# Gated-conv and pooling decoder layer on 8 cores: the opening, the weight-sum buffers and the last tile reordered

**Profiler page.** One profiled execution on the slowest core, in us unless ns is written; L12 is line 12 of the kernel. 1 busy time (PEld: TensorE's weight loads), 2 busy tenths in 40 slices (PEclk: granted clock), 3 DMA queues, 4 the chain that ended last, 5 costly groups with the idle time before them and its releaser, 6 DMA issues.

```text
span 961.7 us, 15645 instructions; the slowest of 8 cores (952.4 to 961.7 us)
## 1 busy us (share of the span) xinstructions
PE 937.6 (97%) x5158; PEld 461.9 (48%) x5158; DVE 641.4 (67%) x1017; ACT 354.7 (37%) x707; POOL 52.4 (5%) x99
## 2 busy tenths in 40 slices
PE   7899999999899999999999999999999999999996
PEld 5654444444354555545544444444444545544443
DVE  3578877884377777778736655670778877662687
ACT  3444332222334444333334544412023666731032
POOL 2300000010000001000000000000000000000000
PEclk8899999999899999999999999999999999999999
DMA  9999998879777866885525757274496842444683
GB/s 180 211 243 183 195 177 160 190 128 179 142 172 169 181 167 149 162 181 121 121 44 136 185 136 125 72 256 154 148 274 130 172 97 57 154 154 130 192 293 129
DMA packets 70687, 155.13 MB, mean 161 GB/s; under 512 B 22480, under 2 KB 41168, under 8 KB 68304
## 3 DMA queue, kind: packets, MB, share of 16 engines
q0 software_dynamic: 13104, 57.15, 36.1%
q1 hardware_dynamic: 56064, 92.49, 31.2%
q10 hardware_dynamic: 1440, 4.49, 1.2%
HBM read 173.11 MB, written 33.69 MB: 215 GB/s over the span
## 4 chain that ended last, share of the span: by engine, by line
PE 90%; DMA 5%; issue 2%; DVE 1%; ACT 1%; POOL 0%; DVEq 0%; ACTq 0%; SPq 0%; POOLq 0%
PE PS L144 89%; DMA wd_d<-AR 2%; DMA AR<-x_p 2%; DMA AR<-w_o 1%; DMA AR<-w_a 1%; ACT AR L161 1%; DVE AR L164 1%; PE PS L148 1%; DVE AR L174 0%; POOL AR L129 0%; ACT WPG L161 0%; DVE AR L169 0%; DVE STAT L552 0%; DVEq L229 0%; ACT STAT L161 0%
## 5 line engine op out<-in xcount | busy, mean ns | idle before, releaser
L144 PE MATMUL PS<-AR 128*128 128x512 bf16 (+1 forms) x4920 | 914.9, 348 | 6.9 <-DMA AR<-w_o 6.0
L144 PEld LDWEIGHTS PS<-AR 128*128 128x128 bf16 x4920 | 443.5, 99 | 467.9 <-issue 13.2
L164 DVE TENSOR_TENSOR AR<-AR 128x512 bf16<-128x512 f32 (+13 forms) x353 | 265.1, 781 | 53.5 <-ACT AR L161 35.0
L164 DVE TENSOR_TENSOR AR<-PS,AR 128x512 f32<-128x512 f32 (+1 forms) x235 | 145.0, 642 | 129.4 <-PE PS L144 93.5
L161 ACT ACTIVATE AR<-PS 128x512 f32<-128x512 f32 (+2 forms) x217 | 126.8, 606 | 252.1 <-PE PS L144 226.6
L161 ACT ACTIVATE AR<-AR 128x1024 bf16<-128x1024 f32 (+4 forms) x123 | 93.6, 767 | 148.4 <-DVE AR L164 121.9
L161 ACT ACTIVATE AR<-PS,CS 128x512 f32<-128x512 f32 (+1 forms) x80 | 48.9, 621 | 77.0 <-PE PS L144 65.0
L174 DVE SCALAR_TENSOR_TENSOR AR<-AR,CS 128x512 f32<-128x512 f32 (+1 forms) x80 | 53.7, 671 | 32.5 <-ACT AR L161 15.0
L161 ACT ACTIVATE AR<-AR,CS 128x512 f32<-128x512 f32 (+1 forms) x40 | 26.3, 658 | 90.1 <-DVE AR L164 74.1
L174 DVE SCALAR_TENSOR_TENSOR AR<-AR,STAT 128x1024 bf16<-128x1024 f32 (+2 forms) x35 | 43.8, 1253 | 4.2 <-DVE STAT L450 1.2
L450 DVE RECIPROCAL STAT<-STAT 128x1 f32<-128x1 f32 x34 | 5.4, 159 | 51.4 <-ACT STAT L161 51.4
(11 more groups left out here) (45 smaller groups left out, 131.0 us busy)
## 6 DMA issues: line engine op xcount, KB each, us to landing
AR<-wd_d SPq DMA_DIRECT2D x56, 512.0 KB, 5.2
AR<-x_p SPq DMA_DIRECT2D x32, 512.0 KB, 8.7
AR<-w_up POOLq DMA_DIRECT2D x16, 1024.0 KB, 9.6
wd_d<-AR SPq DMA_DIRECT2D x16, 896.0 KB, 9.6
AR<-w_m POOLq DMA_DIRECT2D x16, 768.0 KB, 11.7
x_d<-AR SPq DMA_DIRECT2D x17, 512.0 KB, 3.3
AR<-x_d SPq DMA_DIRECT2D x17, 512.0 KB, 8.0
AR<-w_dn POOLq DMA_DIRECT2D x16, 512.0 KB, 8.6
```

What stands on the lines that cost most here:

```text
L144: return self.add("pe", lambda e: e.matmul(out, lhsT, rhs, start=start, stop=stop, skip_group_check=skip), reads=[lhsT, rhs], writes=[out] ...
L164: return self.add(eng, lambda e: e.tensor_tensor(out, in0, in1, op), reads=[in0, in1], writes=[out], name=name)
```

**Timings so far.**

| from the profile before | |
|---|---|
| span of the eight cores, us | 953.7, 961.4, 952.6, 961.5, 961.7, 952.4, 961.7, 953.3 |
| busy share (core 6) | TensorE 97%, VectorE 67%, ScalarE 37%, GpSimd 5% |
| TensorE busy, granted clock, DMA share, 10 to 20 us | 6.95 us, 0.66, 1.06 |
| the same, 20 to 30 us | 10.00 us, 1.00, 1.05 |
| the same, 30 to 40 us | 6.75 us, 0.83, 0.83 |
| the same, 40 to 50 us | 9.47 us, 0.83, 1.05 |
| moved in the first four stretches of 10 us | 193, 165, 248, 150 GB/s |
| TensorE waits for w_o, core 6 / core 1 / core 0 | 6.0 / 5.3 / 1.6 us |
| TensorE runs unbroken from, core 6 / core 0 | 47.62 / 45.80 us |
| weight-sum store, issue to landing, median | 9.6 us |

**Task.**

```python
h  = rmsnorm(x, g_pre_mix); p = h @ w_in          # xv | b | c | u | two gates
z  = c * xv                                       # "conv block": columns xv, c, b
ya = (b * causal_dwconv3(z)) @ w_out_conv
yb = pool_scale * grouplinear(trailing_mean(u) - u)
merged = sigmoid(g1 + b1) * ya + sigmoid(g2 + b2) * yb
x  = x + rmsnorm(merged @ w_o, g_post_mix)
f  = square(relu(rmsnorm(x, g_pre_mlp) @ w_up)) @ w_down
y  = x + rmsnorm(f, g_post_mlp)
# also out: the last 2 rows of z and the last 15 rows of u
```

**Patch.** The first eight x tiles are requested at once, and weight chunks no longer wait for the first x tile. The opening takes blocks 0 and 1 in turn, token tile by token tile (`h_mm`), with PSUM banks kept aside while a block is unfinished (`held`), and runs the elementwise part (`h_ew`) when a block is full. `Arena` counts a weight-sum buffer as taken for two more steps (`hold`), a late w_o weighs 12 and a late sum buffer 2, there are 220 trials, and the last three sums of the first group move to other steps. At the end, the scaling of tile 14 and its addition come before the evictions, and the last tile's statistic comes before a multiplication.

```diff
 class Arena:
-    TRIALS = 160
+    TRIALS = 220
...
-            f, l, lead = first[key], last[key], need.get("lead")
+            f, l, lead = first[key], last[key] + need.get("hold", 0), need.get("lead")
...
         def bank():
-            b = min(range(8), key=lambda i: bank_used[i])
+            b = min((i for i in range(8) if i not in held), key=lambda i: bank_used[i])
...
+        def h_mm(j, tg, c, subs):
+            bk = hb.setdefault((j, tg), [])
+            while len(bk) <= c:
+                bk.append(bank())
+                held.add(bk[-1])
+            if subs is None:
+                a_mm(j, tg, bk, None, (c,))
+            else:
+                for s_ in subs:
+                    a_mm(j, tg, bk, (s_ * 128, s_ * 128 + 128), (c,))
+
+        def h_ew(j, tg, mid=()):
+            held.difference_update(hb[j, tg])
+            a_ew(j, tg, hb.pop((j, tg)), mid)
+
         def head():
...
             warm(22)
             x_norm(0)
-            for i in range(3):
-                x_norm(i + 1, "act" if i == 2 else "dve")
-                x_tr(i)
-            bk = (bank(), bank(), bank())
-            a_mm(0, 0, bk, (0, 128), (0,))
...
-            a_ew(0, 0, bk)
-        step(a_keys(0, 0), head)
+            x_norm(1)
+            x_tr(0)
+            h_mm(0, 0, 0, (0,))
+            x_tr(1)
+            h_mm(0, 0, 1, (0,))
+            x_norm(2, "act")
+            h_mm(0, 0, 0, (1,))
+            h_mm(0, 0, 1, (1,))
+            h_mm(0, 0, 2, (0, 1))
+            x_tr(2)
+            x_norm(3)
+            for c in range(3):
+                h_mm(0, 0, c, (2,))
             x_tr(3)
+            h_mm(1, 0, 0, (0, 1, 2))
+            x_norm(4, "act")
+            for c in range(3):
+                h_mm(0, 0, c, (3,))
+            x_tr(4)
+            h_mm(1, 0, 0, (3,))
+            h_mm(1, 0, 1, (0, 1, 2, 3))
+            x_norm(5)
+            h_ew(0, 0, [lambda: x_tr(5)])
+        step(a_keys(0, 0) + a_keys(0, 1), head)
 
         def head2():
-            bk = (bank(), bank(), bank())
-            a_mm(1, 0, bk)
-            x_norm(4, "act")
-            a_ew(1, 0, bk)
-            x_norm(5)
-        step(a_keys(0, 1), head2)
+            h_mm(1, 0, 2, (0, 1, 2, 3))
+            x_norm(6, "act")
+            h_ew(1, 0, [lambda: x_tr(6)])
+            for s_ in range(2):
+                for c in range(3):
+                    h_mm(0, 1, c, (s_,))
+            x_norm(7)
+        step(a_keys(0, 0) + a_keys(0, 1), head2)
 
         def head3():
...
+            for c in range(3):
+                h_mm(0, 1, c, (2,))
+            x_tr(7)
+            h_mm(2, 0, 0, None)
+            for c in range(3):
+                h_mm(0, 1, c, (3,))
+            h_ew(0, 1)
+            h_mm(2, 0, 1, None)
+            h_mm(2, 0, 2, None)
+            h_ew(2, 0)
+        step(a_keys(0, 0) + a_keys(0, 2), head3)
+        a_unit(1, 1)
         a_unit(2, 1)
...
-            loads[("o", nh)] = dict(n=8192, lead=7)
+            loads[("o", nh)] = dict(n=8192, lead=5, cost=12)
...
-            P.tt("dve", c[:, 0:512], c[:, 0:512], GPO[:, 0:512], ALU.mult, name="gp0")
             sa = ps[0][0]
             P.stt("dve", s0, sa, 1.0 / D, s0, ALU.mult, ALU.add, name="s1e")
+            P.tt("dve", c[:, 0:512], c[:, 0:512], GPO[:, 0:512], ALU.mult, name="gp0")
...
+                        if fin2 == 14:
+                            down_scale(half, fin2)
+                            down_add(half, fin2, "pool")
                         for t, b in done:
...
-        u_list = [n0 + 1 + 2 * c for c in range(9)] + [n0 + 24, n0 + 32] + [n1 + 2 + 4 * c for c in range(5)]
+        u_list = [n0 + 1 + 2 * c for c in range(8)] + [n0 + 22, n0 + 28, n0 + 35] + [n1 + 2 + 4 * c for c in range(5)]
...
-            loads[("st", c)] = dict(n=9216, early=n0 - 4, lead=4)
+            loads[("st", c)] = dict(n=9216, early=n0 - 4, lead=4, hold=2, cost=2)
...
-        for i in range(4):
+        for i in range(8):
             load_x(i)
...
                 deps = ()
-                if key == ("a", 0, 0, 0):
-                    deps = [xload[0]]
-                elif key == ("a", 0, 3, 0):
-                    deps = [xload[5]]
+                if key == ("a", 0, 3, 0):
+                    deps = [xload[7]]
                 issue(key, deps)
-                if key == ("a", 0, 2, 2):
-                    for i in range(4, 8):
-                        load_x(i, [wl[("a", 0, 1, 0)]] if i == 4 else ())
```

More of the change, by code:

```diff
@@ L421, in build_program @@
         bank_used = [0] * 8
+        held = set()
         def touch(b):
@@ L639, in warm @@
                      signal=(i == n - 1))
+        hb = {}
+        def h_mm(j, tg, c, subs):
[11 more added lines that the diff above has]
+            a_ew(j, tg, hb.pop((j, tg)), mid)
         def head():
@@ L645, in head @@
             x_norm(0)
-            for i in range(3):
-                x_norm(i + 1, "act" if i == 2 else "dve")
-                x_tr(i)
-            bk = (bank(), bank(), bank())
-            a_mm(0, 0, bk, (0, 128), (0,))
-            a_mm(0, 0, bk, (128, 256), (0,))
-            a_mm(0, 0, bk, (256, 384), (0,))
-            a_mm(0, 0, bk, (0, 128), (1,))
-            x_tr(3)
[L655 to L658, removed]
@@ L659, in head @@
-            a_ew(0, 0, bk)
-        step(a_keys(0, 0), head)
-        def head2():
-            bk = (bank(), bank(), bank())
-            a_mm(1, 0, bk)
-            x_norm(4, "act")
-            a_ew(1, 0, bk)
-            x_norm(5)
-        step(a_keys(0, 1), head2)
-        def head3():
[L671 to L689, removed]
+            x_norm(1)
[3 more added lines that the diff above has]
+            h_mm(0, 0, 1, (0,))
@@ L1256, in fn @@
                             tail_lo(15)
[L1257 to L1262, removed]
+                        if fin2 is not None and fin2 != 14:
+                            down_fin(half, fin2)
                     step(w, fn)
```

**Forecast.** TensorE, busy 97% of the span, was taken to set the time, with gains only where it idles or is throttled. Opening 5.5, w_o 8 and end 0.5 sum to 14 us: 962.8 to about 949, 8 in 10 within 943 to 955.

**After the run.** The kernel needs nearly the same time, 0.38% less.

The changed kernel takes 960.07 us (median of ten executions), the kernel before beside it 963.29 us: ratio 0.9962, 95% interval 0.9952 to 0.9973. That is 3.2 us less, where 14 were forecast. Some executions, of either kernel, ran with one die at a visibly lower clock and much longer; the ratios here leave them out.

A forecast was written before the change was run, and what follows sets the result against it.

The forecast's parts named there:

- The opening: Start of the kernel, slowest core: the point reached at 47.62 us should come near 42 us, 5 to 6 us less.
- 8.5 were forecast: Behind the opening, slowest core: 8 us less from the w_o wait and its lower clock, 0.5 at the end.
- the two-block order: In the opening: leaves about 18 us of work ahead of the eighth x tile, estimated at 32 to 34 us.
- The forecast's worst case: Opening and loads: shared queues delay first x tiles, TensorE stutters, another load is late; about 967 us; slower given 0.04.
- The w_o wait: TensorE's 6.0 us wait for w_o, released by a store: removed, with about 2 us of lower clock behind it.
- The end: The 1.25 us ahead of the last statistics loses perhaps half a microsecond.

**Why the prediction was wrong.**

**Main cause.** The change moves two things against each other. It takes away a wait of 5 to 7 us for w_o in four of eight cores, and it makes the opening, counted to the transposition of the ninth x tile, about 3 us longer. In the profiled executions, on the slowest core before (core 6), 961.7 us were 68.5 us of opening and 893.2 us behind it; on the slowest core after (core 5), 959.1 us are 73.2 and 885.9. The part behind the opening fell by 7.3 us, where 8.5 were forecast, and the opening rose by 4.7 us, where 5.5 less were forecast: the opening is what kept the gain small. With the old opening put back, the kernel took 957.4 us beside 962.4 us of the kernel before on that chip, 5 us less; the whole change, with the new opening, gained only 3.2 us (963.29 to 960.07). With one move in TensorE's order in the new opening (block 2's 24 matmuls ahead of the transposition of tile 6, the seventh) the kernel went from 959.9 to 957.5 us. So the order of TensorE's work is how the opening lost.

**The opening: forecast 5 to 6 us less, measured 3 us more in the mean.** This is the step that failed: that the two-block order, with 18 us of work ahead of the last tile, only waits for that tile. The prediction counted the work ahead of the eighth x tile (18 us), put that tile's arrival at 32 to 34 us, and let TensorE run freely from there, so that a point then reached at 47.6 us should come near 42 us. The tile came even earlier, by 26.35 us on the slowest core, yet TensorE transposed it only at 45.6 us there and at 42 to 44 us on the others. TensorE takes its work in the order in which it was written, and there it waited three times for weight chunks (5.1 us on the slowest core, up to 18.97 us), 1.5 us while VectorE moved a transposed tile and took a reciprocal, and 3.3 us for the norm of tile 6, whose reciprocal stood behind block 0's elementwise work in VectorE's queue. Arrival of data was taken as the only limit; the order of three engines' queues was not read. The ninth transposition, behind the same work in both kernels, started at 67.6 us in the mean of eight cores before and 70.6 us after; idle time of TensorE between 10 and 60 us rose from 7.7 to 10.6 us, by as much.

**Why the old order did better.** It ran block 0, and then blocks 1 and 2 whole on the first four tiles (48 matmuls of 512 columns, some 10.6 us at 0.22 us each) while tiles 4 and 5 arrived and went through the norm, so from 20 to 30 us TensorE was busy 9.5 us in the mean of the cores before and 7.9 us after. The new order works on blocks 0 and 1 alone and keeps block 2 for later. Putting back that reserve gained 2.4 us. Taking away only the 3.3 us wait, by an earlier norm of tile 6, gained nothing in time (960.2 us): without work in hand TensorE stood 1.8 us at the next tile, and its idle time stayed at 10.3 us.

**Loading side by side: neither gain nor cost.** With the new loads (eight tiles requested at once, chunks beside them) and the old order of engine work the ninth transposition started at 68.2 us, with the old loads at 68.0 us, and the kernel took 957.8 against 957.4 us. With the new loads TensorE was busy 5.6 instead of 7.4 us between 10 and 20 us (means of the cores), and the old order of work won this back from 30 to 40 us (8.5 instead of 5.7 us), where the later tiles came earlier: on one core a wait of 5.16 us fell to 0.59. The new order did not win it back (5.4 and 6.3 us in the same stretches). So the idle time up to 20 us comes with the new loads, and the new order is why it was not made up for. On the slowest cores the DMA engines' share was 1.02 to 1.06 from 10 to 30 us after and 1.05 to 1.06 before: the order of loads only chose who waited. The Trainium skill (Trainium Kernel Development and Optimization, Key Constraints) says that loads issued from different engines run on the same 16 DMA engines and interleave. The trace agrees in so far as the share was no higher with both queues at work. The forecast's worst case, in which shared queues delay the first tiles, did happen in this small measure.

**The w_o wait: the mechanism was right and the size nearly, but less of it reached the time.** The prediction read the releaser as a store of weight sums in flight, not the VectorE operation that the profile named on the slowest core. With one thing changed in the kernel before, that a weight-sum buffer counts as taken for two more steps, no core waited for w_o, and on five cores of the kernel before, the one with the longest wait among them, the profile names the store itself. Behind the ninth transposition the four cores that waited took 893.2 us in the mean before; with that one thing changed the eight cores took 886.0 us, 7.2 us less, where the prediction had 8. But the time is that of the slowest of eight cores, and with this wait gone the differences between their openings decide: with the old opening put back, the ninth transposition starts at 66.4 to 69.2 us, a new wait for weight sums takes up to 1.2 us, and the slowest core has 955.9 us, not the 952 to 953 us of the best cores before. So 5 us of the 8.5 forecast for this term and the end reached the time there.

**The end: not shown.** Half a microsecond was forecast. From the last matmul to the end of the span the eight cores take 6.7 to 6.8 us instead of 7.6 to 7.7. But with the old opening put back and the new end kept they take 7.5 to 7.7 us. So the new order at the end gave some 0.1 us by itself, and why the rest came with the new opening is open.

**The clock adds to both sides.** In the changed kernel, run beside the move of block 2, TensorE's granted clock from 30 to 40 us, the stretch with the 3.3 us wait, was 0.82 to 0.86 in six cores, from 40 to 50 us still 0.80 to 0.83 in three, and it was 1.00 in all cores in both stretches with block 2 ahead. The 72 short matmuls behind that wait took 6.43 us on a core with 0.86 and 0.80, and 4.18 us on two with 1.00. It is not the main cause: with the norm of tile 6 moved ahead, six of eight cores had 1.00 from 30 to 50 us, and the time was 960.2 us all the same. The Trainium skill (TensorE: Matmul & The Clock Gate, Part 1) says that "the default state is throttled, and activity releases the throttle". The trace agrees in part: with the wait filled all eight cores had 1.00, but two of eight had it with the wait as well.

**What stays open.** Block 2 ahead of tile 6 brought the new opening to 68.2 us, which is where the old one stands (68.0), and no further, with 9.1 us idle left. Of these 6.7 us lie before 30 us, at the weight chunks and the first tiles. Whether an earlier arrival of the chunks, a shorter norm or the clock would bring them back was not separated.

**What to carry to other kernels.**

When data arrive earlier, read each engine's queue in order before counting a gain: an engine that works in its written order needs independent work in hand at each place where it may wait, and removing one wait without that moves it to the next. A kernel's time over several cores is the slowest core's; removing a wait that only some have gains the distance to the core that is then slowest, not the length of the wait. A buffer is free when its store has landed, not when the store is issued, and the profile may name a compute operation that ended close by.

**What was not expected of the hardware.**

The same program on cores of one chip kept different clocks through the opening. In the profiled execution of the changed kernel cores 5 and 0 began their first matmuls on x within 0.3 us of each other, at 12.83 and 12.59 us. Core 5 then had a granted clock of 0.65 from 20 to 30 us and core 0 had 1.00; 0.65 lies between TensorE's two levels, 1.2 and 2.4 GHz, and 1.00 is the upper one. On core 5 and then on core 0, after the same wait:

```profile
23.17 2.72 PE L144 MATMUL PS<-AR 128*128 128x128 bf16 x24 [1.48 <-DVE STAT L553]
```

```profile
22.14 1.50 PE L144 MATMUL PS<-AR 128*128 128x128 bf16 x24 [1.48 <-DVE STAT L553]
```

After the later wait of 3.3 us for tile 6 the same 72 short matmuls took 6.53 us on core 5 and 4.18 us on core 0. The ninth transposition came at 73.2 us on core 5 and 70.6 us on core 0, and core 5 was the slowest. By core it started at 69.3 to 73.2 us after and at 66.4 to 68.9 us before, and the slowest core pays this spread.

That four of eight cores waited for w_o was not chance either. In the 23 executions of the kernel before that the ratios of the experiments count, the cores fall into two groups, 951 to 954 us and 957 to 964 us, and of the pairs 0 and 1, 2 and 3, 4 and 5, 6 and 7 exactly one core was in the longer group in 89 of 92 cases; which one changed between executions. In the profiled execution the weight-sum store issued at 222 to 224 us, 896 KB on every core, landed after 6.3 to 7.5 us in the four cores that hardly waited and after 9.8 to 12.8 us in the four that did, one of each pair. What the cores of a pair share that makes it so was not tested.
